# Router stage of a two-layer hybrid kernel: squares summed on VectorE, token transposes reordered, half the keep products

### What does this kernel compute?

```python
def _rmsnorm(x, g):
    xf = x.astype(jnp.float32)
    y = xf * lax.rsqrt(jnp.mean(xf * xf, axis=-1, keepdims=True) + EPS)
    return (y * g.astype(jnp.float32)).astype(x.dtype)

def _grouped_moe(h, w_router, b_router, w_gate, w_up, w_down):
    t = h.reshape(b * s, d)
    scores = jax.nn.sigmoid(t @ w_router)
    sel = scores + b_router
    ...
    _, e_idx = lax.top_k(jnp.where(in_group, sel, -jnp.inf), TOP_K)
    w_sel = jnp.take_along_axis(scores, e_idx, axis=-1)
    w_sel = w_sel / jnp.sum(w_sel, axis=-1, keepdims=True)
    ...
    for e in range(N_EXPERTS):
        he = jax.nn.silu(t @ w_gate[e]) * (t @ w_up[e])
        y = y + gates[:, e:e + 1] * (he @ w_down[e])

x = x + _grouped_moe(_rmsnorm(x, norm_ffn_g[l]), w_router, b_router, ...)
```

### What does the change do?

The logits of three quarters come first, without the token sums. VectorE adds the squares of the second and third quarter into those of the first (`add_squares`), and the token sums are made of that sum and of the last quarter. Both blocks of token transposes stand behind the end of the scores: the first ahead of the turned scores, the second behind them. There are 14 keep products instead of 28. The first chunk of a pair of experts waits for one piece fewer of the gathered tokens.

```diff
-                def route(i):
-
+                def logits(i):
 
                     pe.wait_ge(s["squares"], (l * 3 + 2) * 4 + i + 1)
                     for k in (2 * i, 2 * i + 1):
-                        block = slice(k * S, (k + 1) * S)
-                        mm(ROUTE[:, 0:S], wr[:, k * (E + 1):k * (E + 1) + P], xT[:, block], start=k == 0, stop=False)
-                        m = mm(ROUTE[:, 0:S], token_sum, tmp[:, block], start=False, stop=k == KD - 1)
+                        mm(ROUTE[:, 0:S], wr[:, k * (E + 1):k * (E + 1) + P], xT[:, k * S:(k + 1) * S], start=k == 0, stop=False)
+
+                def token_sums(i):
+
+                    for k in (2 * i, 2 * i + 1):
+                        m = mm(ROUTE[:, 0:S], token_sum, tmp[:, k * S:(k + 1) * S], start=False, stop=k == KD - 1)
                     return m
...
                 pe.wait_ge(s["router_ready"], l + 1)
-                route(0)
-                route(1)
+                for i in range(3):
+                    logits(i)
+                pe.wait_ge(s["squares_added"], l * 2 + 2)
+                token_sums(0)
+                logits(3)
+                token_sums(3).then_inc(s["routed"], 1)
                 pe.wait_ge(s["scaled"], l * 4 + 2)
                 turn_tokens(0)
-                route(2)
-                route(3).then_inc(s["routed"], 1)
-                pe.wait_ge(s["scaled"], l * 4 + 4)
-                turn_tokens(1)
                 pe.wait_ge(s["route_copied"], l + 1)
                 for b in range(TB):
                     m = nc.tensor.transpose(ROUTE[:, S + b * P:S + (b + 1) * P], route_rows[:, b * P:(b + 1) * P], ident)
                 m.then_inc(s["route_turned"], 1)
-                keep_clock(28)
+                pe.wait_ge(s["scaled"], l * 4 + 4)
+                turn_tokens(1)
+                keep_clock(14)
...
-                        pe.wait_ge(s["xg_ready"], g * 4 + 4)
                         for q in range(PAIR):
+                            if q < 2:
+
+                                pe.wait_ge(s["xg_ready"], g * 4 + 3 + q)
...
+                def add_squares(i):
+
+                    dve.wait_ge(s["squares"], (l * 3 + 2) * 4 + i + 1)
+                    ve.tensor_tensor(tmp[:, 0:512], tmp[:, 0:512], tmp[:, i * 512:(i + 1) * 512], ALU.add).then_inc(s["squares_added"], 1)
+                    dve.wait_ge(s["squares_added"], l * 2 + i)
...
                         if u > CH_XO:
                             for j in (JOB[u], JOB[u] + 1):
                                 freed(dve, l, j)
+                                if j == JOB[u]:
+                                    add_squares(2)
                                 scale_quarter(j - JOB[CH_XO])
...
                             freed(dve, l, j)
                             scale_quarter(j - JOB[u])
+                        add_squares(1)
```

More of the change, by code:

```diff
@@ L183, in build @@
             att_scores att_max att_exp att_probs att_T att_pT att_o
-            router_ready scaled routed route_copied route_turned route_root route_inverse router_sig tok_T tok_hi tok_split chosen ranks sweeps_known count_due
+            router_ready scaled squares_added routed route_copied route_turned route_root route_inverse router_sig tok_T tok_hi tok_split chosen ranks sweeps_known count_due
             expert_used zeroed onehot_ready gated_link gated_ready gathered xg_ready gate_copied up_copied turned he_silu
```

### Where does the old version spend its time?

One profiled execution on the slowest core, in us unless ns is written; L12 is line 12 of the kernel. 1 busy time (PEld: TensorE's weight loads), 2 busy tenths in 40 slices (PEclk: granted clock), 3 DMA queues, 4 the chain that ended last, 5 costly groups with the idle time before them and its releaser, 6 DMA issues.

```text
span 1153.5 us, 18593 instructions
## 1 busy us (share of the span) xinstructions
PE 1098.2 (95%) x7002; PEld 985.4 (85%) x7004; DVE 966.0 (84%) x1101; ACT 766.0 (66%) x831; POOL 0.2 (0%) x4
## 2 busy tenths in 40 slices
PE   5999999999999999999899999999999999999996
PEld 5999999988888788888689999999888887878885
DVE  6999976654899999999969997847469999999997
ACT  5644554544798888888644446535468888888885
POOL 0000000000000000000000000000000000000000
PEclk9999999999999999999999999999999999999998
DMA  9654445431799999999825444543329999999990
GB/s 383 229 179 151 157 143 182 154 101 65 285 369 363 354 366 354 373 370 357 339 95 172 173 146 147 182 160 134 110 101 359 352 359 365 378 349 374 351 360 37
DMA packets 40375, 287.77 MB, mean 249 GB/s; under 512 B 4480, under 2 KB 4736, under 8 KB 5632
## 3 DMA queue, kind: packets, MB, share of 16 engines
q1 hardware_dynamic: 40320, 287.00, 67.0%
HBM read 285.93 MB, written 1.05 MB: 249 GB/s over the span
## 4 chain that ended last, share of the span: by engine, by line
PE 83%; ACT 8%; issue 4%; DVE 4%; DMA 1%; SPq 0%; ACTq 0%; DVEq 0%
PE bank L370 10%; PE bank L372 10%; PE bank L371 10%; PE bank L594 9%; PE bank L595 8%; PE bank L575 5%; PE bank L607 5%; PE bank L608 5%; PE bank L541 5%; PE bank L533 4%; ACT whi L648 3%; PE bank L332 2%; DVE a_lo L922 1%; DVE tmp L932 1%; ACT gates L648 1%
## 5 line engine op out<-in xcount | busy, mean ns | idle before, releaser
L922 DVE TENSOR_TENSOR wlo<-raw,whi 128x2048 fp32r<-128x2048 f32 x268 | 605.5, 2289 | 88.8 <-ACT whi L648 86.8
L648 ACT ACTIVATE whi<-raw 128x2048 fp32r<-128x2048 f32 x268 | 508.0, 1912 | 76.8 <-PE bank L372 37.3
L370 PE MATMUL bank<-a_hi,whi 128*128 128x256 f32 x960 | 276.8, 288 | 6.3 <-DVE a_lo L922 6.2
L372 PE MATMUL bank<-a_hi,wlo 128*128 128x256 f32 x960 | 271.6, 283 | 0.0
L371 PE MATMUL bank<-a_lo,whi 128*128 128x256 f32 x960 | 271.5, 283 | 0.0
L370 PEld LDWEIGHTS bank<-a_hi,whi 128*128 128x128 f32 x960 | 184.0, 192 | 10.4 <-DVE a_lo L922 5.3
L371 PEld LDWEIGHTS bank<-a_lo,whi 128*128 128x128 f32 x960 | 184.1, 192 | 1.2 <-issue 1.0
L372 PEld LDWEIGHTS bank<-a_hi,wlo 128*128 128x128 f32 x960 | 184.0, 192 | 0.0
L607 PE MATMUL bank<-whi,b_lo 128*128 128x512 f32 x256 | 110.8, 433 | 0.0
L594 PE MATMUL bank<-whi,xg_odd 128*128 128x512 f32 x256 | 106.0, 414 | 2.3 <-ACT b_hi L648 2.3
L594 PE MATMUL bank<-whi,b_hi 128*128 128x512 f32 x256 | 105.8, 413 | 2.0 <-ACT xg_odd L648 1.7
(11 more groups left out here) (201 smaller groups left out, 1481.0 us busy)
## 6 DMA issues: line engine op xcount, KB each, us to landing
raw<-experts_in SPq DMA_DIRECT2D x192, 1024.0 KB, 6.6
raw<-dense_in SPq DMA_DIRECT2D x76, 1024.0 KB, 4.9
qk<-mem_in SPq DMA_DIRECT2D x2, 1024.0 KB, 8.9
xT<-x_in SPq DMA_DIRECT2D x1, 1024.0 KB, 4.8
out<-tmp SPq DMA_DIRECT2D x4, 256.0 KB, 2.4
const<-constants_in SPq DMA_DIRECT2D x1, 730.5 KB, 6.3
const<-constants_in SPq DMA_DIRECT2D x1, 512.0 KB, 17.3
vec<-vectors_in SPq DMA_DIRECT2D x1, 282.0 KB, 6.5
```

What stands on the lines that cost most here:

```text
L370: mm(out, hi[:, w], src[0][:, x], start=k == 0, stop=False)
L372: m = mm(out, lo[:, w], src[0][:, x], start=False, stop=k == rows - 1)
L648: return activate(out, src, ACT.Copy)
L922: return ve.tensor_tensor(out, src, hi.bitcast(F32), ALU.subtract)
```

### How long did it take before?

| | before |
|---|---|
| median of 3 runs | 1161.29 us |
| the profiled execution's own time | 1155.72 us |
| its span | 1153.5 us |
| TensorE products (PE) busy | 1098.2 us (95%) |
| VectorE (DVE) busy | 966.0 us (84%) |
| ScalarE (ACT) busy | 766.0 us (66%) |
| chain that ended last, by engine | PE 83%; ACT 8%; issue 4%; DVE 4%; DMA 1% |
| granted TensorE clock over the execution | 0.997 |
| expert chunks loaded | 192, of 1 MB each |

### What happened to the run time?

Run time went down by 1.0%.

The changed kernel takes 1149.92 us, the median of 5 executions from 1145.33 to 1152.64; the kernel before takes 1161.26 us beside it. The ratio is 0.9896, with a 95% interval from 0.9863 to 0.9929: 11.3 us less. The profiled execution is the fastest of the five, 1145.33 us with a span of 1143.5 us and a mean granted clock of 0.993; the others went down to 0.985.

What follows compares the result with a forecast made beforehand. The prediction took the keep block, ending last by 4.88 us, to hold back the ranks. Ranks 7.4 us earlier a layer make 14.8 us over two layers: 1161.3 - 14.8 = 1146.5 us, range 1144.5 to 1150.0.

Steps and rivals of the forecast that it cites:

- The main cause of the gain: Router stage: the 28 keep products, 12.09 us, end last, 4.88 us behind the small operations; fourteen take 6.05 us.
- The term of 7.4 us a layer: Router stage: the ranks wait for `chosen` and start at about 276.65 us instead of 284.08.
- VectorE's additions of squares: Router stage, beside the additions to x: two additions of 0.64 us each on VectorE, said to cost nothing.
- The second addition: Router stage, VectorE: should end near 265.3 us, with TensorE still in the third quarter's logits.
- The step that missed: TensorE's clock, taken as granted in full up to the expert stage, as in the kernel before.
- the rival: Gathers and first expert products: half clock for some 18 us a layer gives back 9 us, near 1165; slower had 0.03.
- The loads moved along: Expert stage: loads start with the experts' use of their buffers, so all moves earlier together with the ranks.
- Waiting for one piece fewer of the first gather: Start of the experts: waiting for three pieces of the first gather instead of four gives 0.1 us at most.

### Why was the prediction right in its direction and short of its size?

Forecast were 1146.5 us (1144.5 to 1150.0); measured were 1149.92. The range held it by 0.08 us, and the gain was 11.3 us, not 14.8. That it was inside was luck: four more executions of the same kernel had a median of 1150.55 us, outside the range.

**The main cause of the gain was named rightly.** TensorE's 28 keep products, 12.09 us long, ended last ahead of the ranks, and TensorE reached the ranks 4.88 us after `chosen`, each token's two experts, was there. With 14 of them and the shorter router sums the ranks wait for `chosen` alone: VectorE reads them at 277.93 us instead of 284.92, 6.99 us earlier, and 6.95 us earlier once more in the second layer. The two halves measured by themselves: 14 keep products alone bring the read forward by 4.55 us, until `chosen` is the later one; the added squares and moved transposes alone, with 28 keep products, by 1.52 us, and that version took 1160.27 us, the time of the kernel before, with a low clock behind both ranks in its trace. Together they give what neither does, because each removes the bound on the other: 4.55 + 2.38 us (counted from the first logits, the turned scores end that much earlier) = 6.93.

**The term of 7.4 us a layer, by which the ranks were to come earlier, was 0.4 too large.** The step that said VectorE's additions of squares "cost nothing" failed: the first stands ahead of the last additions to x, these end 0.7 us later, ScalarE squares them later, and TensorE waits for the third quarter's squares, 0.21 us. The second addition did end in time, at 265.49 us, with TensorE in those logits until 265.88. The rest is at the ranks: where TensorE has waited 0.34 us for `chosen`, the chain counts 0.41 us for their first product, and 0.14 us where it follows the keep products at once, as it then starts, at 283.92, ahead of their end at 284.08. The four end 0.27 us later for it. These two make 0.48 us, about the 0.4 us by which the term missed.

**The step that missed was the clock.** The sum took the granted clock of the kernel before, full up to the expert stage, for the new schedule too, and told a fall only as a rival, one long enough to cost 9 us a layer and to make the kernel slower, which had 3 in 100. It falls to half in the gathers behind the ranks in three of four such stages that two traces of the changed kernel show, and costs 2.7 to 4.4 us each time: the clock was back at full after 6.8 us in two of them and 10.2 us in the third, where the rival had it low for 18. With two keep products put between the ranks and the gathers, in the 0.74 us for which TensorE sits idle there, the changed kernel took 1143.38 us (0.9850 of the kernel before, timed beside it) where without them it took 1150.55 (0.9901 of the kernel before beside it), and its clock stayed at 1.00 there in both layers. By the two ratios the two products gave back 5.9 us. So idle time that was left in place took back a good part of the gain.

**What the prediction took for the clock's cause was wrong.** It tied a fall to the shorter keep block. With the new order and all 28 keep products the clock fell behind both ranks as well (0.71 and 0.75). Whether the shorter block makes a fall likelier stays open: with the gap unfilled it fell in five of six traced stages behind 14 keep products and in two of four behind 28. And the kernel before gained from the same two products, 1161.2 to 1157.83 us. The starting point, a median of 1161.3 us, thus seems to hold such losses already, and the trace that the sum was read from, of an execution of 1155.72 us, holds none there: page and median were of different executions. No trace of a slower execution of the kernel before was taken, so this is inferred. With the gap filled in both, the difference is 1157.83 - 1143.38 = 14.5 us, near the forecast 14.8 and the 13.9 us that the schedule gives; unfilled it was 11.3 us, and 9.9 us in a second comparison.

The Trainium skill, "TensorE: Matmul & The Clock Gate", "Part 1: The HAM clock gate", says that the clock has two levels, half and full, and that its monitor runs freely and does not start anew with a kernel, so that one kernel differs from run to run. The traces agree on the levels, 0.50 and 1.00, and on the difference between runs: the same kernel took from 1145.2 to 1152.6 us, with mean granted clocks from 0.993 down to 0.985. That the monitor is the reason for this difference, no run here shows.

**The loads moved along, as forecast.** From the read of the ranks to the last scatters the expert stage takes 286.49 us against 286.54 where the clock is full. Waiting for one piece fewer of the first gather gave nothing: TensorE starts the experts 0.11 us behind its last product ahead of them, as before.

Open is whether and why the changed kernel loses more than the kernel before, 5.9 us against 3.3, by the ratios, when the two products are added to each. The intervals of the ratios leave 0.7 to 11.3 us for the one and 0.8 to 5.7 for the other, so even the difference isn't shown, and with one trace or two of each kernel no run shows what would make it.

### What carries over to other kernels?

Where filler work and a chain of small operations run side by side, shorten the longer one only until they meet, and then change both: each alone brought the ranks forward by 4.5 and 1.5 us a layer, both by 7. Look for gaps of the engine that the filler leaves open: in the new order 12 us of products ahead of a 0.74 us gap did not hold the clock, two products in the gap did. Work out a gain from the profiled execution, but look at how its own time and granted clock lie among the timed ones; if it is the fastest, part of the median is not on the page.

### What did the runs show of the hardware that was not expected?

- TensorE's granted clock fell to half 0.6 to 2.6 us after an idle stretch of 0.74 us behind four thin products had ended, in the new order with 28 keep products even though TensorE had been busy for 12.09 us without a break ahead of them. In four traces of kernels with that gap that differ from the kernel before, it fell in 7 of 8 stages; in the kernel before in 0 of 2; with two products of 0.43 us in the gap in 0 of 6.
- The first of the four thin products counts 0.14 us on the chain right behind others and 0.41 us after TensorE has waited 0.34 us.
- Sixteen scatter records stand behind the experts, after TensorE has sat idle for 3.7 to 3.8 us (3.69 us ahead of the kernel before's first ones, 3.79 ahead of its second). They took 3.72 us in two of sixteen stages and 5.1 to 6.6 us in the others, at 1.2 GHz for part or most of it, in the kernel before too (5.41 in its second layer).
- In four of the eight traces the mean granted clock was 0.72 from 16 to 22 us, and 1.00 there in the other four, with nothing changed in that part of the kernels: the same kernel had both.
